# Side work of a sample attention in earlier ticks, and key and value rows stored in one place

## The edit

SyncE no longer stores the projection's rows as they are copied. All of them, the prompt's in three transfers and the samples' in ten, are issued behind the first 16 cache pages, and the pages of step 1 are issued when all the stores have landed. In the sample attention, side work is placed in other ticks, earlier ones except for `least` (2 to 3), and several of VectorE's parts are joined in one tick. GpSimd's mask of chunk n waits for VectorE's `r` of n instead of ScalarE's `spread` of n-1.

```diff
--- before.py
+++ after.py
@@ -1679,7 +1679,7 @@
     kn, sq, ss = c.v(KVM["kn"], 5, 2, NKV, HD), c.v(KVM["sq"], 5, 2, NKV, HD), c.v(KVM["ss"], 5, 8)
     vt, kt = c.v(ATT["vtok"], 4, 2, 256), c.v(ATT["kt"], 2, 2, NT)
     weights = [c.load(f"kv_weights{f}_loaded") for f in range(FT)]
-    stored, late, moved = c.load("kv_stored"), c.load("new_kv_stored"), c.load("window_moved")
+    stored, moved = c.load("kv_stored"), c.load("window_moved")
     tiles = [(t, P if t < 4 else NB * TS) for t in range(5)]
     bank = [c.ps[k // 2][:, 512 * (k % 2):512 * (k % 2 + 1)] for k in (0, 2, 3, 4, 5, 6, 7)]
     turned = c.ps[0][:, 512:1024].rearrange("p (r a n) -> p r a n", r=2, a=2)
@@ -1713,27 +1713,22 @@
                 sp.dma_start(c.v(KVM["w"] + f * 1536, 1536), d["wkv"][:, f * 1536:(f + 1) * 1536]).then_inc(
                     *weights[f].more())
             sp.dma_start(d["s_win"][:, 0:WIN - TS, :], d["state_win"][:, TS:, :]).then_inc(*moved.more())
-            for t in range(4):
-                for n, br in of(t):
-                    sp.wait_ge(*(V if n % 2 else A).at("kv", f"copy{n}"))
-                    sp.dma_start(d[("p_cmp", "p_slc", "p_win")[br]][t * P:(t + 1) * P, :], kv[:, t, br, :]).then_inc(
-                        *stored.more())
             sp.wait_ge(*T.at("kv", "mm14"))
             sp.dma_start(w, d["wcmp"]).then_inc(*got.more())
             sp.dma_start(pe_, d["pe"]).then_inc(*got.more())
             for u in range(NU):
                 if u == 1:
                     sp.wait_ge(*V.at("kv", "last"))
+                    sp.wait_ge(*A.at("kv", "copy14"))
+                    for br, n in enumerate(("p_cmp", "p_slc", "p_win")):
+                        sp.dma_start(d[n].rearrange("(t p) n -> p t n", p=P), kv[:, 0:4, br, :]).then_inc(*stored.more())
+                    for br, n in enumerate(("s_cmp", "s_slc")):
+                        sp.dma_start(d[n], kv[0:NB * TS, 4, br, :]).then_inc(*stored.more())
+                    for b in range(NB):
+                        sp.dma_start(d["s_win"][b, WIN - TS:, :], kv[b * TS:(b + 1) * TS, 4, 2, :]).then_inc(*stored.more())
                     sp.wait_ge(*T.at("kv", "segments"))
+                    sp.wait_ge(*V.at("kv", "normed4"))
                     sp.wait_ge(*stored.all())
-                if u == 2:
-                    sp.wait_ge(*V.at("kv", "copy13"))
-                    sp.wait_ge(*A.at("kv", "copy14"))
-                    for br, n in enumerate(("s_cmp", "s_slc")):
-                        sp.dma_start(d[n], kv[0:NB * TS, 4, br, :]).then_inc(*late.more())
-                    for b in range(NB):
-                        sp.dma_start(d["s_win"][b, WIN - TS:, :], kv[b * TS:(b + 1) * TS, 4, 2, :]).then_inc(*late.more())
-                    sp.wait_ge(*late.all())
                 if u == 2:
                     sp.wait_ge(*T.at("cmp", "turned4"))
                 if u >= 3:
@@ -2455,7 +2450,7 @@
                     mm = pe.matmul(near[cols, 256 + TS * br:256 + TS * (br + 1)], x,
                                    kt[r, br, pair, SEQ + j * TS:SEQ + (j + 1) * TS], start=True, stop=True)
             mm.then_inc(*T.step(f"near{j}"))
-        if j < NB and k == 2:
+        if j < NB and k == 1:
             pe.wait_ge(*V.at(seg, f"cprob{j}"))
             if j >= 3:
                 pe.wait_ge(*V.at(seg, f"kept{j - 3}"))
@@ -2465,12 +2460,12 @@
             mm.then_inc(*T.step(f"cturn{j}"))
             pe.wait_ge(*A.at(seg, f"nexp{j}"))
             pe.transpose(near[0:16, 384:512], n16, ident).then_inc(*T.step(f"nturn{j}"))
-        if i >= 1 and k == 8:
+        if i >= 1 and k == 5:
             pe.wait_ge(*V.at(seg, f"oa{i - 1}"))
             if j < NB:
                 pe.wait_ge(*V.at(seg, f"pct{j}"))
             pe.transpose(aside[0:HD, 0:P], oa, ident).then_inc(*T.step(f"back{i - 1}"))
-        if j < NB and k == 7:
+        if j < NB and k == 6:
             pe.wait_ge(*V.at(seg, f"pct{j}"))
             pe.wait_ge(*A.at(seg, f"pn{j}"))
             pe.wait_ge(ngot[j % 2].sem, 32 * (j // 2 + 1))
@@ -2490,21 +2485,20 @@
             act.wait_ge(*V.at(seg, f"near{j}"))
             act.activation(s3[:, 0:NCS], s3[:, 0:NCS], ACT.Exp, bias=mn[j % 3][:, CMPP:CMPP + 1], scale=-1.0,
                            accum_out=ln[j % 3][:, CMPP:CMPP + 1]).then_inc(*A.step(f"cexp{j}"))
-        if j < NB and k == 1:
             for br, p in enumerate((NEWS, NEWW)):
                 x = n16[:, TS * br:TS * (br + 1)]
                 act.activation(x, x, ACT.Exp, bias=mn[j % 3][:, p:p + 1], scale=-1.0,
                                accum_out=ln[j % 3][:, p:p + 1]).then_inc(*A.step(f"nexp{j}"))
-        if j < NB and k == 3:
+        if j < NB and k == 1:
             act.wait_ge(*T.at(seg, f"nturn{j}"))
             act.activation(pn[0:16], near[0:16, 384:512], ACT.Copy).then_inc(*A.step(f"pn{j}"))
-        if i >= 1 and k == 4:
+        if i >= 1 and k == 3:
             b = i - 1
             act.wait_ge(*V.at(seg, f"least{b}"))
             for lo, hi, z in ((0, NCHK + 1, 0), (NEWW, WINP + 1, 1)):
                 act.activation(w["w"][:, lo:hi], mn[b % 3][:, lo:hi], ACT.Exp, bias=w["least"][:, z:z + 1],
                                scale=-1.0).then_inc(*A.step(f"w{b}"))
-        if j < NB and k == 8:
+        if j < NB and k == 6:
             act.wait_ge(*T.at(seg, f"npv{j}"))
             if j >= 2:
                 act.wait_ge(*V.at(seg, f"oa{j - 2}"))
@@ -2534,7 +2528,7 @@
 
             v.scalar_tensor_tensor(out=s3[:, 0:NCS], in0=s3[:, 0:NCS], scalar=TINY, in1=s3[:, 0:NCS],
                                    op0=ALU.is_ge, op1=ALU.mult).then_inc(*V.step(f"cprob{j}"))
-        if j < NB and k == 3:
+        if j < NB and k == 2:
             v.wait_ge(*T.at(seg, f"cturn{j}"))
             g4 = aside[:, 0:256].rearrange("p (s n) -> p s n", n=4)
             v.tensor_reduce(imp[:, 0:NBLK - 1], g4, AX.X, ALU.add).then_inc(*V.step())
@@ -2546,7 +2540,6 @@
                 *V.step(f"pct{j}"))
             v.wait_ge(*V.own())
             v.tensor_tensor(impa, imp, c.c("forced"), ALU.max).then_inc(*V.step())
-        if j < NB and k == 4:
             v.wait_ge(*V.own())
             v.max(w["top"], impa).then_inc(*V.step())
             v.wait_ge(*V.own())
@@ -2560,11 +2553,11 @@
             v.tensor_scalar(x, impa, -0.5, -1e30, ALU.is_gt, ALU.mult).then_inc(*V.step())
             v.wait_ge(*V.own())
             v.tensor_tensor(x[:, 0:NBLK - 1], x[:, 0:NBLK - 1], step, ALU.add).then_inc(*V.step(f"blocks{j}"))
-        if b >= 0 and k == 2:
+        if b >= 0 and k == 3:
             for z, (lo, hi) in enumerate(((0, NCHK + 1), (NEWW, WINP + 1))):
                 v.tensor_reduce(w["least"][:, z:z + 1], mn[b % 3][:, lo:hi], AX.X, ALU.min).then_inc(
                     *V.step(f"least{b}"))
-        if b >= 0 and k == 5:
+        if b >= 0 and k == 4:
             wt, lw, total = w["w"], w["lw"], w["sum"]
             gate = lambda z: grow[:, b, z:z + 1]
             v.wait_ge(*A.at(seg, f"w{b}"))
@@ -2580,19 +2573,14 @@
                 v.tensor_scalar(wt[:, lo:hi], wt[:, lo:hi], total[:, z:z + 1], gate(1 + z), ALU.mult,
                                 ALU.mult).then_inc(*V.step())
             v.wait_ge(*V.own())
-        if b >= 0 and k == 6:
-            wt = w["w"]
-            v.wait_ge(*V.own())
             x = oc[b % 2]
             v.wait_ge(*A.at(seg, f"o{b * TURN + NCHK}"))
             v.tensor_tensor(x, x, wt.unsqueeze(2).to_broadcast([P, PIECES, HD]), ALU.mult).then_inc(*V.step())
-        if b >= 0 and k == 7:
-            x = oc[b % 2]
             v.wait_ge(*V.own())
             if b >= 1:
                 v.wait_ge(*T.at(seg, f"back{b - 1}"))
             v.tensor_reduce(oa, x.rearrange("p a n -> p n a"), AX.X, ALU.add).then_inc(*V.step(f"oa{b}"))
-        if b >= 0 and k == 8:
+        if b >= 0 and k == 6:
             v.wait_ge(*T.at(seg, f"back{b}"))
             for g, pair, r, cols in groups:
                 v.tensor_copy(o[r, HG * pair:HG * (pair + 1), SEQ + b * TS:SEQ + (b + 1) * TS],
@@ -2669,8 +2657,7 @@
                 g.wait_ge(*V.at(seg, f"blocks{i}"))
                 if n >= 2:
                     g.wait_ge(*V.at(seg, f"n{n - 2}"))
-                if n >= 1:
-                    g.wait_ge(*A.at(seg, f"spread{n - 1}"))
+                    g.wait_ge(*V.at(seg, f"r{n}"))
                 g.tensor_tensor(masks[n % 2].rearrange("p (a n) -> p a n", n=64),
                                 rel.unsqueeze(1).to_broadcast([P, 8, 64]),
                                 blocks[i % 2][:, 8 * ch:8 * ch + 8].unsqueeze(2).to_broadcast([P, 8, 64]),
```

## The program it belongs to

```python
def key_side(h):
    kv = (rms_norm(h, kv_norm) @ w_kv).reshape(B, T, 3, 2, N_KV, HEAD_DIM)
    return kv[:, :, 0], kv[:, :, 1], kv[:, :, 2]      # rows of the three branches, also outputs
...
def cmp_slc_chunk(q, q_pos, kc, vc, e_pos, omap, fetch):
    s = einsum('btghd,bngd->bgthn', q, kc) - slopes * dist_c
    p = masked_softmax(s, dist_c >= 0)
    o_c = einsum('bgthn,bngd->btghd', p, vc)          # compressed branch
    imp = einsum('bgthn,ns->bgts', p, omap)           # importance of each block of 64 tokens
    score = where(forced, BIG, where(j <= cur, imp, -BIG))
    top_val, idx = lax.top_k(score, 16)
    ...
    o_s = softmax attention over the 16 selected blocks
    return o_c, o_s
...
o = gate[..., 0:1] * o_c + gate[..., 1:2] * o_s + gate[..., 2:3] * o_w   # o_w: window of 512
```

## The kernel as it stood

| | before |
|---|---|
| median of 3 runs | 2680.91 us (2678.92 to 2681.02) |
| the profiled execution | 2678.92 us |
| its span | 2677.2 us |
| PE busy | 2465.2 us (92%) |
| DVE busy | 1343.5 us (50%) |
| ACT busy | 864.8 us (32%) |
| POOL busy | 757.4 us (28%) |
| HBM traffic | 105 GB/s over the span |

### Its profile

The page is one execution under the profiler, slowest core; times in us unless marked ns, Lnnn a source line. Parts: engine busy times, 40 slices in busy tenths (PEclk is TensorE's granted clock), DMA queues, the critical chain, the costliest instruction groups (busy, mean ns, idle before and its releaser), DMA issues. The chain is left out here.

```text
span 2677.2 us, 61514 instructions
## 1 busy us (share of the span) xinstructions
PE 2465.2 (92%) x25232; PEld 1972.9 (74%) x25232; DVE 1343.5 (50%) x2793; ACT 864.8 (32%) x1975; POOL 757.4 (28%) x452
## 2 busy tenths in 40 slices
PE   4999799986899999989999898998999988999998
PEld 2777699964699999954444375555777767999998
DVE  6315565535467772021233425775777715777700
ACT  2205333313122121110111115775888802212210
POOL 0001000110267665200000003773222204777641
PEclk8999899977899999999999988997999988999999
DMA  2111000011212223151898310005777611222231
GB/s 105 47 63 63 8 4 12 28 72 37 77 64 86 82 77 113 53 223 42 308 325 284 118 52 9 2 2 177 253 252 255 214 57 65 87 79 86 87 104 61
DMA packets 109009, 276.47 MB, mean 103 GB/s; under 512 B 13609, under 2 KB 14506, under 8 KB 106730
## 3 DMA queue, kind: packets, MB, share of 16 engines
q1 hardware_dynamic: 108778, 273.19, 29.4%
HBM read 264.42 MB, written 16.97 MB: 105 GB/s over the span
## 5 line engine op out<-in xcount | busy, mean ns | idle before, releaser
L334 PE MATMUL ps<-parts 128*128 128x288 f32 x6144 | 816.9, 295 | 6.5 <-POOL parts L303 6.5
L334 PEld LDWEIGHTS ps<-parts 128*128 128x128 f32 x6144 | 815.7, 188 | 7.4 <-POOL parts L303 7.4
L303 POOL TENSOR_TENSOR parts<-kept,parts 128x1024 fp32r<-128x1024 f32 (+1 forms) x120 | 320.5, 2671 | 118.3 <-ACT parts L298 111.0
L308 POOL TENSOR_TENSOR parts<-kept 128x1024 fp32r<-128x1024 f32 (+1 forms) x92 | 190.9, 2076 | 400.0 <-DMA kept<-in_wall 207.1
L2199 POOL TENSOR_SCALAR mix<-mix 128x128 f32<-128x128 f32 (+3 forms) x128 | 136.7, 1086 | 563.6 <-DVE mix L2173 563.6
L1608 PE MATMUL ps<-mix,kept 128*128 128x512 f32 (+1 forms) x544 | 229.8, 581 | 2.7 <-DMA mix<-in_cmp_pool 2.7
L1608 PEld LDWEIGHTS ps<-mix,kept 128*128 128x128 f32 x544 | 101.6, 194 | 124.4 <-issue 120.7
L1547 DVE TENSOR_TENSOR kept<-kept,ps 128x576 f32<-128x576 f32 x16 | 12.1, 756 | 251.1 <-PE ps L334 251.1
L2674 POOL TENSOR_TENSOR mix<-mix 128x512 f32<-128x512 f32 x64 | 67.1, 1048 | 249.6 <-ACT mix L2698 198.3
L689 PE MATMUL ps<-mix 128*128 128x288 f32 x512 | 124.7, 406 | 2.7 <-DVE mix L494 2.4
L689 PEld LDWEIGHTS ps<-mix 128*128 128x128 f32 x512 | 97.1, 190 | 30.3 <-DVE mix L494 2.8
(11 more groups left out here) (454 smaller groups left out, 4721.7 us busy)
## 6 DMA issues: line engine op xcount, KB each, us to landing
mix<-in_cmp_pool SPq DMA_DIRECT2D x256, 256.0 KB, 5.1
mix<-in_slc_pool SPq DMA_DIRECT2D x192, 256.0 KB, 3.6
kept<-in_wall SPq DMA_DIRECT2D x88, 512.0 KB, 3.2
mix<-in_wall SPq DMA_DIRECT2D x48, 512.0 KB, 3.2
kept<-in_wdown SPq DMA_DIRECT2D x32, 704.0 KB, 4.0
kept<-in_slc_pool SPq DMA_DIRECT2D x64, 256.0 KB, 3.6
out_s_win<-in_state_win SPq DMA_DIRECT2D x1, 8064.0 KB
mix<-in_wkv SPq DMA_DIRECT2D x8, 768.0 KB, 9.3
```

Source lines behind the costliest of these rows:

```text
L303: return e.tensor_tensor(low.bitcast(F32R), whole, high, ALU.subtract)
L308: e.tensor_tensor(high.bitcast(F32R), whole, c.c("one").to_broadcast([P, whole.shape[1]]), ALU.mult).then_inc(*steps.step())
L334: mm = pe.matmul(out, l[:, f, :].bitcast(F32R), m[:, first + f, a:b].bitcast(F32R), start=first + f == 0 and k == 0, stop=last and f == n ...
```

## On the chip

The kernel now needs 2.4% more time.

| | before | after |
|---|---|---|
| median | 2679.91 us (4 runs, 2678.62 to 2681.02) | 2745.31 us (4 runs, 2741.63 to 2747.21) |
| ratio, 95% interval | | 1.0243 (1.0225 to 1.0261) |
| span of the profiled execution | 2677.2 us | 2737.9 us |
| projection and compression | 385.7 us | 393.2 us |
| sample attention | 316.0 us | 368.2 us |

The change made the kernel 2.4% slower, 65 us by the medians and 60.7 us by the two profiled spans; the profiled execution of the changed kernel, 2739.69 us, is a little shorter than each of the four runs of the median. The last two lines are read from TensorE's timeline: from the first product of the key and value projection to the first of the query projection, and from the first full tick of the sample attention to the first product behind it. They give 7.5 + 52.2 = 59.7 us of the 60.7.

The account below looks back on a forecast made before the run. TensorE was taken to set the pace where the change acts; 24 + 15 - 6 + 10 = 43 us of added waiting gave 2722 us, between 2700 and 2744, with a chance of 0.90 for slower.

Parts of the forecast that it names:

- The first wait: Sample attention, tick 1: TensorE waits for VectorE's compressed probabilities, 3.4 us a sample over 7 samples, 24 us.
- The second wait: Sample attention, tick 5: TensorE waits for VectorE's combination, joined in tick 4; 2.2 us a sample, 15 us.
- The waits that were to vanish: Sample attention: about 6 us of waits standing there before the change should go.
- The stores: Key and value rows stored behind the first 16 pages delay the next 16: about 10 us of TensorE waiting.
- The way to a faster kernel: VectorE and ScalarE run ahead, earlier masks shorten VectorE's chain, stores hide: some 2672 us; chance of faster 0.06.

## Review

### Why the direction was right and the size too small

The main cause of the measured outcome: in the sample attention TensorE, which had stood for 16 us in 316, must now wait in order for side work that VectorE does in the same tick or has piled up in one tick. That is 40 us of idle time, and around the longer waits the clock falls, another 12 us on the same products; the moved stores add 8 us. Together 60 us, of a measured span longer by 60.7. That the moved side work is the cause in this stage shows in two runs that left it where it was: with the stores alone moved the stage took 316.8 us, with GpSimd's earlier mask alone 316.4, against 316.0 before and 368.2 with the whole change.

- **The first wait, for the compressed probabilities whose transposes moved from tick 2 to tick 1, was right in kind, and its size in part by luck: 24 us forecast, 23.9 measured.** The forecast, 3.4 us a sample, read the end of the scores and the end of VectorE's probabilities in the profile before (2.5 us apart) and added nearly 1 us for two exponentials moved ahead. It counted 0.48 us for each, an operation and its accumulator read end to end, but these overlap: the two hold ScalarE up by 0.57 us in the changed kernel. The tick read in the changed kernel, one of the longest, stands for 3.68 us by other parts: ScalarE's share of the delay is about 0.55 us (VectorE's first operation starts 2.57 us behind the start of the spread instead of 2.02), and the last step of the probabilities, beside GpSimd's mask, takes 0.7 us longer, of which 0.1 comes back in an earlier step that the mask no longer meets. The forecast had the earlier mask only as a help; with its wait put back where it was, the seven waits took 19.6 us.
- **The second wait, for the combination, was right within 2 us: 15 forecast, 13.3 measured.** The combination of the pieces, brought into one tick, makes 6.0 us of work there, in one stretch, and ends behind the time at which TensorE asks for it. With it spread over four ticks again, the stage took 14.2 us less, and VectorE's busy time stayed the same.
- **The clock was left out: 12.1 us.** This is the step that failed. The sum priced each wait by its length, as if TensorE went on afterwards at the speed of before. Behind a wait of 3.68 us the granted clock was 0.61 over 4 us, with TensorE busy throughout, and eight records of the spread took 2.08 instead of 1.16 us. With 12 needless products in each of seven waits the stage took 10.3 us less, and TensorE's busy time without them was 301.8 us, against 300.3 before the change. The 12.1 us is a net figure: before the change the first 12.2 us of the stage ran at 0.50 and its inside at 1.00, after it the first 4.2 us, and the inside at 0.96 in the mean, with nine falls. By the products, which took seven falls and 10.6 us of busy time away, nine cost some 14 us, an estimate. The Trainium skill's page TensorE: Matmul & The Clock Gate (Part 1, the clock gate) tells of a gate that lets through all or half of the clock's pulses, by how busy the engine has been of late. The trace agrees on the two levels: 1.00 across that wait, 0.50 from 2041.9 to 2045.2 us.
- **The waits that were to vanish did not, and this step failed too: 6 us taken off, 3 us added.** The forecast let about 6 us of the old waits go. Of those in the middle of the stage, the waits for VectorE's PSUM copies rose from 2.3 to 5.4 us, since the copy comes behind the side work in VectorE's order. Other small waits were about as long as before.
- **The stores were right in kind: 10 us forecast, 8 measured.** TensorE stood 9.7 us for the second step of pages; two shorter waits for pages of before, 2.7 us, went.
- **The way to a faster kernel, in which VectorE and ScalarE run ahead while TensorE stands, did not come.** The forecast gave each of them about a third of a tick to spare. By their busy time in the stage before (226.5 and 264.1 of 316.0 us) VectorE had 28% and ScalarE 16%, so the reading of ScalarE was wrong. TensorE's order is fixed: while it stands at the transposes, the chunk products that would feed the others stand too. Nor did the earlier mask decide the time: alone it left the kernel at 0.9994 of before, and with it put back the changed kernel took 2749.01 us, no less.

In terms: 24 + 15 - 6 + 10 = 43 us forecast; 23.9 + 13.3 + 3.1 + 12.1 + 8 = 60.4 us read. The forecast lacks 12 us of clock and 9 us of waits that it took for gone and that grew, less 4 us by which the second wait and the stores were priced too high.

What stays open: the shares of the two placements. With the transposes and the choice of blocks put back the stage fell by 20.4 us, though the wait was 23.9 us and the clock's share some 10 more, since the choice of blocks then lay just ahead of the combination and the wait for that one rose from 17.8 to 22.4 us. With the combination put back it fell by 14.2 us. That is 34.6 of the 52.2 us; the two together were not put back, nor all the side work with the stores and the mask left as changed. The time by the medians grew by some 5 us more than the profiled span, as the profiled execution was a short one; no trace shows where those 5 us lie.

### What to carry to other kernels

Where one engine sets the pace and works in order, place what it needs of a slower engine at least one round behind its making: a step asked for in the round in which it is made costs the whole rest of that chain, even when the slower engine has time to spare on average. Look at the load of each round, not at the share of the stage: VectorE was busy for 72% of it, and 6 us of work in a round of 3.75 made TensorE wait about 2 us for it. And price a long wait of TensorE above its length, by the granted clock of the stretches around it; here that was 12.1 us on 40, about a third as much again.

### What the runs showed of the hardware

- The clock can fall behind the wait instead of in it. In five of the changed kernel's seven waits for the probabilities it did: after 3.68 us without a product the first 1.4 us of matmuls ran at full speed, and only then the records became about twice as long, for some 3 us. In the other two (3.62 and 3.01 us) it had fallen before the products came back, so that the transposes themselves took 1.22 us instead of 0.70:

```profile
1861.54 1.22 PE L2457 MATMUL ps<-mix,kept 128*128 128x256 f32 x2 [3.62 <-DVE mix L2529]
```

- The length of one wait does not decide it. Three times two waits of 1.74 and 0.39 us came close together; the spread behind them took 2.08 us in two cases and 1.16 in the third. After one of 2.32 us alone it took 1.16 us.
- Work added to an engine shortened the kernel: 20.6 us of products whose result is never read, put where TensorE stood, took 13 us off the time (2731.97 against 2745.31 us).
- A VectorE operation with both operands in SBUF took 1.14 us in the tick shown beside a GpSimd operation that had started 0.32 us ahead of it, and 0.43 us without; it ended 0.27 us behind GpSimd's. The Trainium skill's page SBUF — State Buffer (Who interferes with whom) says that such an operation and one of GpSimd that reads SBUF shut each other out, the first to issue holding the port. The two runs in which only the mask's wait was changed agree: 0.43 us in the mean with the late mask, 1.17 with the early one.
